# TensorE issues the logits of two key tiles in a row, once in every two slots of the attention

## The edit

The logits of an even slot are no longer issued in that slot. They are issued in the odd slot after it, directly ahead of that slot's own logits. Every other instruction keeps its place, banks and waits are the same, and ScalarE's and VectorE's programs are unchanged.

```diff
         for g, (hd, t) in enumerate(tiles):
-            self.pe_logits(pe, w, hd, t, g)
+            if self.logits_behind(i, g):
+                for b in self.logits_behind(i, g):
+                    self.pe_logits(pe, w, *tiles[b], b)
             self.pe_head_stages(pe, w, i, g)
             self.pe_fill(pe, w, i, g)
             while v <= g - self.lag(*tiles[v]):
...
+    def logits_late(self, i, g):
+        return g % 2 == 0 and g + 1 < len(self.stream(i))
+
+    def logits_behind(self, i, g):
+
+        if self.logits_late(i, g):
+            return ()
+        return (g - 1, g) if g > 0 and self.logits_late(i, g - 1) else (g,)
```

## The program it belongs to

```python
def diff_attention(q, k, v, q_pos, k_pos, rel_bias, lam, g_subln, lam_init):
    bias = jnp.transpose(rel_bias[t5_bucket(k_pos[None, :] - q_pos[:, None])], (2, 0, 1))
    visible = (k_pos[None, :] // CHUNK) <= (q_pos[:, None] // CHUNK)
    logits = jnp.einsum('bqhmd,bkhmd->bhmqk', q, k) * (DK_A ** -0.5)
    logits = jnp.where(visible, logits + bias[None, :, None], NEG_INF)
    p = jax.nn.softmax(logits, axis=-1)
    attn = p[:, :, 0] - lam * p[:, :, 1]
    o = jnp.einsum('bhqk,bkhd->bqhd', attn.astype(v.dtype), v)
    return rms_norm(o, g_subln) * (1.0 - lam_init)
```

## The kernel as it stood

| | |
|---|---|
| three timed runs, us | 3803.17, 4080.89, 4220.28 |
| profiled execution, us | 3804.61 |
| its span, slowest core (8 cores: 3775.9 to 3803.1) | 3803.1 |
| mean granted clock of TensorE, all cores | 0.931 to 0.932 |
| PE busy | 3249.3 us (85%) |
| ACT busy | 1915.1 us (50%) |
| DVE busy | 1706.2 us (45%) |
| exponentials without a bias column (L1573), x1024 | 967.6 us, 988 ns each; ACT idle before them 305.0, of it 194.4 for PE L914 |
| logits (L914), x2304 | 448.1 us busy; idle before 94.8, of it 53.4 for ACT L1573 |
| values (L931), x2304 | 681.8 us busy; idle before 5.6 |
| chain that ended last | PE 69%, DMA 10%, ACT 8%, DVE 7%, issue 6% |

### Its profile

How to read it: one execution, slowest core, us unless ns; L and a number is a source line. 1 busy time by engine, 2 the same in 40 slices (tenths; PEclk the granted TensorE clock), 3 DMA queues, 4 the chain that set the end, 5 groups by cost and what they waited for, 6 DMA issues and landing times.

```text
span 3803.1 us, 59615 instructions; the slowest of 8 cores (3775.9 to 3803.1 us)
## 1 busy us (share of the span) xinstructions
PE 3249.3 (85%) x19678; PEld 1374.0 (36%) x19678; DVE 1706.2 (45%) x2978; ACT 1915.1 (50%) x2979; POOL 349.5 (9%) x547
## 2 busy tenths in 40 slices
PE   4867676789988999989999989999999999998745
PEld 3333233334433443344333433334333342223334
DVE  2524332454455445643565346643465435663121
ACT  3244312653375237732775267762777617992142
POOL 1310131001000100010011000100011000000000
PEclk9968888999999999999999999999999999999856
DMA  8867899425442544344434453335434243223426
GB/s 156 147 126 159 173 181 214 150 84 159 157 156 80 146 163 156 95 127 179 154 101 115 144 198 98 104 102 185 154 99 115 72 172 107 63 62 122 166 87 233
DMA packets 248273, 519.10 MB, mean 136 GB/s; under 512 B 38809, under 2 KB 185440, under 8 KB 220456
## 3 DMA queue, kind: packets, MB, share of 16 engines
q1 hardware_dynamic: 129658, 329.93, 26.0%
q0 software_dynamic: 118320, 185.37, 21.8%
HBM read 489.22 MB, written 87.30 MB: 152 GB/s over the span
## 4 chain that ended last, share of the span: by engine, by line
PE 69%; DMA 10%; ACT 8%; DVE 7%; issue 6%; POOL 0%; DVEq 0%; ACTq 0%; POOLq 0%; SPq 0%
PE psall L788 12%; PE psall L931 12%; PE psall L914 8%; PE psall L1120 8%; PE psall L1124 8%; PE psall L1141 6%; PE psall L1087 3%; PE psall L966 3%; DMA s_wring<-wu 3%; ACT s_ffT L1573 2%; DMA s_ktb<-KT 2%; PE psall L976 2%; PE psall L786 1%; DMA s_wring<-w_ada 1%; PE psall L743 1%
## 5 line engine op out<-in xcount | busy, mean ns | idle before, releaser
L1573 ACT ACTIVATE s_ffT<-psall 128x1024 bf16<-128x1024 f32 (+3 forms) x1024 | 967.6, 988 | 305.0 <-PE psall L914 194.4
L931 PE MATMUL psall<-s_ffT,s_vsb 128*128 128x512 bf16 (+2 forms) x2304 | 681.8, 381 | 5.6 <-ACT s_ffT L1573 4.5
L914 PE MATMUL psall<-s_qT,s_ktb 64*128 64x512 bf16 (+2 forms) x2304 | 448.1, 381 | 94.8 <-ACT s_ffT L1573 53.4
L1120 PE MATMUL psall<-s_hN,s_wring 128*128 128x512 bf16 (+1 forms) x1584 | 360.1, 372 | 63.4 <-DMA s_wring<-wu 50.2
L2157 DVE TENSOR_TENSOR s_lg<-s_lg,s_ffT 128x1024 f32<-128x1024 f32 x296 | 363.9, 1229 | 109.1 <-ACT s_ffT L1573 99.8
L788 PE MATMUL psall<-s_wring,s_hO 128*128 128x512 bf16 x1536 | 372.4, 383 | 18.4 <-DVE s_lg L2188 9.1
L2196 DVE TENSOR_TENSOR s_ffT<-psall,s_lg 128x512 bf16<-128x512 f32 (+1 forms) x198 | 126.6, 640 | 540.9 <-PE psall L1124 508.6
L1597 ACT ACTIVATE s_lg<-psall 128x512 f32<-128x512 f32 (+1 forms) x198 | 110.0, 556 | 514.5 <-PE psall L1120 513.7
L1141 PE MATMUL psall<-s_wring,s_ffT 128*128 128x512 bf16 (+1 forms) x1452 | 348.8, 389 | 8.5 <-DMA s_wring<-wd 5.1
L1124 PE MATMUL psall<-s_hN,s_wring 128*128 128x512 bf16 (+1 forms) x1584 | 349.7, 366 | 0.0
L914 PEld LDWEIGHTS psall<-s_qT,s_ktb 64*128 64x128 bf16 x2304 | 117.6, 93 | 543.0 <-issue 541.7
(11 more groups left out here) (271 smaller groups left out, 3553.5 us busy)
## 6 DMA issues: line engine op xcount, KB each, us to landing
s_wring<-Wgu SPq DMA_DIRECT2D x88, 1024.0 KB, 5.5
s_wring<-Wi SPq DMA_DIRECT2D x55, 1024.0 KB, 6.1
s_ktb<-KT SPq DMA_DIRECT2D x288, 128.0 KB, 2.3
s_vsb<-VS SPq DMA_DIRECT2D x288, 128.0 KB, 2.1
s_wring<-Wd SPq DMA_DIRECT2D x32, 1024.0 KB, 5.9
s_rt<-rope POOLq DMA_DIRECT2D x88, 256.0 KB, 4.0
s_wring<-w_in POOLq DMA_DIRECT2D x16, 1024.0 KB, 18.5
s_xo<-xs POOLq DMA_DIRECT2D x32, 512.0 KB, 6.0
```

Of the source, the lines that this page charges most:

```text
L914: mm = pe.matmul(self.ps[:, b, c0:512], lhsT=self.ktb[half, n % KV, cut], rhs=self.qT[half, h, c0:512], start=True, stop=True)
L931: mm = pe.matmul(ps[:, 4 + k, c0:512], lhsT=self.vsb[:, n % KV, cut], rhs=self.P[:, g % RING, k, c0:512], start=first, stop=last)
L1120: mm = pe.matmul(ps[:, bg, 0:T], lhsT=W[:, k, fc * 128:(fc + 1) * 128], rhs=self.hN[:, k, 0:T], start=k == 0, stop=k == 7)
L1573: act.activation(out=self.P[:, g % RING, :, c0:512], in_=ps[:, b0:b0 + 2, c0:512], func=AF.Exp, scale=0.125, bias=bias).then_inc(*m.inc("a ...
```

## Expected

TensorE was taken to bound pairs with fill, ScalarE the last step. Terms of -59, +19 and +18 us sum to -22, called -18 as partly hidden in early steps, from 3803 us: 3785 us, range 3725 to 3835.

## Measured

New time over old: 1.0225, so slower.

The changed kernel is slower: 1.0225 times the time before, with a 95% interval of 1.0159 to 1.029. Four timed runs took 3885.26 to 4172.89 us (median 3927.08) beside 3803.17 to 4220.28 us of before. So it is slower beyond doubt; whether by more than 2% the interval leaves open. The ratio leaves out executions in which one die ran at a lower clock, which is why it isn't the ratio of the medians. The profiled execution took 3885.26 us beside 3804.61 us; its eight cores span 3854.4 to 3883.7 us.

What follows compares the result with a forecast made beforehand.

Steps and rivals of the forecast that it cites:

- What a turn costs: TensorE switching between 64-row logits and 128-row matmuls: about 0.11 us each way, 0.22 us a round; one round saved per two slots.
- The chain of the last step: Last step, without fill: first logits behind values awaiting an exponential, 1.14 us against 0.99; 128 pairs 0.15 us longer, +19 us.
- The step that failed worst: Steps other than the last: 270 pairs with fill, bound by TensorE, each 0.22 us shorter, -59 us.
- The pairs outside the last step without fill: Ends of heads, after the fill is used up: 180 pairs lose about 0.1 us each, +18 us.
- The other side: Most pairs: TensorE awaits second bank, ScalarE first, 0.15 us in each of 576; 3890 us; over 2% slower: chance 0.04.

## Looking back

### Why the prediction was wrong

The prediction was 3785 us, 0.5% faster, with a range to 3835 us and a chance of 0.04 for over 2% slower. The kernel is 2.25% slower (1.0159 to 1.029 as a ratio; its profiled execution took 3885 us against 3805).

**The main cause.** A slot is the work on one key tile; fill is projection work that TensorE does in some slots. In slots without fill ScalarE sets the pace, and pairing takes away TensorE's lead over it. The first logits of a pair now stand behind the values of the tile before, which wait for that tile's exponential; the ring of exponential, values, logits and next exponential is 2.18 us long and holds two exponentials of 1.94 us. With pairs only in the 326 places without fill the kernel is 1.88% slower (1.59 to 2.17%), most of the whole. With pairs only where there is fill, the last step's attention takes its old 265 us again (299.0 us with the change, mean of eight cores). With values one slot later the first wait goes (ahead of values from 79.4 to 14.8 us), and 14 of the last step's 33 us come back; the rest stays because the second logits of a pair then wait for their PSUM banks (ahead of logits from 72.6 to 158.1 us, of it for an exponential 39.3 and 103.1). The first wait shows in the other steps too: with the 326 pairs without fill, TensorE's waits ahead of values for an exponential in the attention of steps 0 to 6 went from 0 to 27 us in the mean of eight cores. Two pairs of banks hold two tiles; here an order in which TensorE fills both at once left ScalarE standing wherever the work between two such fillings (2.12 us with sums, in the kernel with values one slot later) was longer than two exponentials (1.94 us).

**What a turn costs**, about 0.22 us a round in the prediction, holds where the logits that moved had stood behind values: two slots with fill went from 3.45 to 3.23 us. Where they had stood behind sums only 0.11 us is saved; undisturbed pairs with fill saved 0.14 to 0.15 us in the mean. The Trainium skill says on its page "TensorEngine Tiling (Array Packing)", section Key Properties, that changing the tiling mode, and not just the tile, drains TensorE; by that rule each change between 64-row and 128-row matmuls costs and four 64-row matmuls in a row pay once, and the traces agree (four logits matmuls start 0.54 us ahead of the next fill, two of them 0.33 us).

**The chain of the last step** was named rightly and sized at half. The prediction gave its 128 pairs 0.15 us each, 19 us. They lost 33 us in the mean of eight cores, 0.26 us each. The path was nearly right (0.99 + 1.14 = 2.13 us predicted, 2.18 measured; the 0.1 us estimated from an exponential's end to TensorE's start is 0.15 in the trace, 1.17 from start to start less the recorded 1.02); wrong was what it was compared with. Exponentials back to back take 0.94 to 0.97 us and not the mean of 0.99, and TensorE and ScalarE ran two slots in 1.89 us before (3.77 for four). Pairs of slots without sums went from 1.72 to 2.18 us, those with sums from 2.05 to 2.18 (medians of eight cores): before, TensorE's lead let a short pair make up for a long one, and with the change each is as long as the ring. On the slowest core a lower granted clock adds to it (12 us not granted in this step, 4.5 in the mean of the cores), so its step lost 41 us.

**The step that failed worst** is the one that gave 270 pairs with fill 0.22 us each, -59 us, as if TensorE's saved time were the kernel's. There are 250 such pairs. Alone they make the kernel 1.18% slower (0.46 to 1.9%) instead of 1.3% faster; about 25 us of it is theirs, the rest came with a lower granted clock in two of the five executions. Two things were wrong. The saving was 0.15 us a pair, and only in the 145 pairs where TensorE waited in neither kernel (-21 us). And in 94 others TensorE waited, which cost 36 us: its marked idle time in the attention of steps 0 to 6 grew by 40 us. Where it waited shows when the pairs are split. The 133 in the middle of heads change nothing (0.9989, 0.9968 to 1.0009): 15 us saved, 14 us spent on waits. The 117 near the ends of heads add 19 us to the mean span of the cores. There the late logits hold back VectorE's bias and ScalarE's exponential (ScalarE's idle time ahead of the exponentials with a bias column, four of the last eight of each head: 53.9 us before, 51.8 with the pairs in the middle, 108.4 with those near the ends). Behind these, in the same programs, stand the copies that empty PSUM bank 7 for the next fill; 13 of the 40 us stand ahead of fill that waits for such a copy. The Trainium skill's page "Perfetto Trace Analysis", section Tensor Engine Instruction (MATMUL, LD_WEIGHTS), calls ScalarE and VectorE strict FIFO, and this case agrees for VectorE: with pairs only in the middle of heads a copy that needed nothing from the tile ahead of it stood behind that tile's bias, and the fill waited 1.50 us, where it had waited 0.86. Which of the waits near the ends of heads costs how much wasn't tested one by one.

**The pairs outside the last step without fill** were put at 180 with +0.1 us each. There are 198, and they cost 36 us by the run with only pairs without fill (+68 us of mean span, less 32 in the last step), 0.18 us each.

**The other side** of the prediction, its strongest way to a slower kernel, said 3890 us, at 0.04 for over 2% slower: TensorE waits for the second bank and ScalarE for the first, 0.15 us in each of 576 pairs. The time came (3885 us), in good part by luck. ScalarE's waits for logits did grow (194.4 to 286.0 us), but TensorE's waits for a bank did not (ahead of logits, for an exponential: 53.4 us before, 39.3 after); its new waits stood ahead of values, and the second bank came to matter only once those were removed. Nor were the losses even: 0.26 us a pair in the last step, 0.18 in the other pairs without fill, about 0.10 with fill. A slower kernel deserved more than 0.04, because the profile showed ScalarE busy for 93% of the last step: there an earlier TensorE had little to give and a later one could cost.

### What to carry to other kernels

Time saved on an engine is the kernel's only where that engine has work in hand and nobody in its chain of hand-overs gets later. Before bunching work on a double-buffered ring, write down the ring from one buffer's release to the next consumer's start, with everything that now stands in between in program order, and compare it with what the consumer needs for the buffers it still holds, at its gapless rate and not at its mean duration. And test a reordering on the part of the stream where it should gain, alone: here that part didn't gain either, because TensorE spent what it had saved on waiting for VectorE and ScalarE.

### What the runs showed of the hardware that was not expected

At the ends of heads in the last step the changed kernel's slowest core had stretches at the lower clock, where the kernel before had none. Windows of the changed kernel and, last, of the kernel before at the same work (length, busy us and count of TensorE's matmuls, its weight loads, VectorE, ScalarE and GpSimd; the third number from the end is the granted clock, 1.00 is 2.4 GHz and 0.50 is 1.2 GHz):

```profile
3275.00:3278.00 3.00, 1.70 (x8) 0.49 (x8) 1.29 (x2) 3.00 (x5) 0.00 (x0) 1.00 0.48 141
3278.00:3281.00 3.00, 2.66 (x7) 1.36 (x8) 0.10 (x1) 2.31 (x4) 0.00 (x0) 0.63 0.08 26
3281.00:3284.00 3.00, 3.00 (x15) 0.87 (x14) 1.72 (x2) 0.00 (x0) 0.00 (x0) 0.50 0.00 0
```

```profile
3228.00:3231.00 3.00, 2.47 (x11) 1.15 (x12) 0.07 (x1) 3.00 (x6) 0.00 (x0) 1.00 0.40 131
```

TensorE had waited for ScalarE several times in the microseconds ahead (1.70 of 3 us busy), the clock fell, and then six values matmuls took 2.74 us, 0.46 each, where four had taken 1.04 before, which makes about 1.5 for six (my estimate, 0.22 for each further one). So new waits can have a second price: here they were followed by slower work. In this step the part of the clock that was not granted grew from 1.5 to 4.5 us in the mean of the eight cores, and from 0 to 12 us on the slowest. It is a small part of the whole: the share of the clock that was not granted, times the span, came to 265 us in the mean of the cores and runs of the changed kernel and 256 us in those of the kernel before, so at most some 9 of the 90 us. With only the fill pairs it came to 279 us in the mean of five executions that differ by 50 us in this number; in the three that agree it was 265, at a mean span 25 us above before. So there too the clock explains at most some 9 us of the pairs' own loss.
